# Output stage and experts in one block, with three token tiles routed ahead of the fourth

**Trace summary.** One profiled execution on the slowest core, in us unless ns is written; L12 is line 12 of the kernel. 1 busy time (PEld: TensorE's weight loads), 2 busy tenths in 40 slices (PEclk: granted clock), 3 DMA queues, 4 the chain that ended last, 5 costly groups with the idle time before them and its releaser, 6 DMA issues.

```text
span 1916.6 us, 27482 instructions
## 1 busy us (share of the span) xinstructions
PE 1847.2 (96%) x9514; PEld 1501.7 (78%) x9514; DVE 1612.7 (84%) x1737; ACT 1144.0 (60%) x1147; POOL 324.2 (17%) x338
## 2 busy tenths in 40 slices
PE   7999999999999997999999999999999999999996
PEld 6877777876677976888888888888888888888884
DVE  6877677954568588899999999999999999999996
ACT  4423354334464323677777777777777777777773
POOL 2101110020263612411111111111111111111110
PEclk9999999999999998999999999999999999999999
DMA  8545444042001336999999999999999999999994
GB/s 241 164 147 186 154 166 179 23 117 60 1 4 47 97 135 238 312 354 393 394 398 388 399 397 385 394 386 388 394 382 397 392 386 387 399 386 392 381 378 138
DMA packets 176818, 525.12 MB, mean 274 GB/s; under 512 B 30754, under 2 KB 48242, under 8 KB 176754
## 3 DMA queue, kind: packets, MB, share of 16 engines
q1 hardware_dynamic: 152722, 457.48, 62.6%
q0 software_dynamic: 21952, 66.78, 12.0%
q10 hardware_dynamic: 2080, 0.01, 0.1%
HBM read 499.08 MB, written 25.15 MB: 274 GB/s over the span
## 4 chain that ended last, share of the span: by engine, by line
PE 59%; DVE 1%; DMA 1%; SPq 0%; issue 0%; POOL 0%; POOLq 0%; DVEq 0%
PE banks L3779 55%; PE banks L3767 3%; DMA bias_rows<-bias_parts 1%; PE banks L3773 1%; PE banks L3847 0%; DVE expert_weights L4127 0%; DVE x_tokens L4123 0%; PE banks L3868 0%; SPq L3536 0%; SPq L3638 0%; DVE x_tokens L4134 0%; PE banks L3905 0%; DVE h_mix L4149 0%; DVE less_mean L4125 0%; DVE inverse_root L4133 0%
## 5 line engine op out<-in xcount | busy, mean ns | idle before, releaser
L3918 DVE TENSOR_TENSOR weights_lo<-expert_weights,weights_hi 128x2048 fp32r<-128x2048 f32 x384 | 877.1, 2288 | 67.3 <-ACT weights_hi L4165 64.2
L4165 ACT ACTIVATE weights_hi<-expert_weights 128x2048 fp32r<-128x2048 f32 x384 | 738.9, 1926 | 267.1 <-PE banks L3779 266.4
L3779 PE MATMUL banks<-weights_hi,rows_hi 128*128 128x512 f32 x1024 | 319.6, 393 | 0.0
L3779 PE MATMUL banks<-weights_hi,rows_lo 128*128 128x512 f32 x1024 | 315.9, 390 | 0.0
L3779 PE MATMUL banks<-weights_lo,rows_hi 128*128 128x512 f32 x1024 | 274.6, 390 | 0.0
L3779 PEld LDWEIGHTS banks<-weights_hi,rows_hi 128*128 128x128 f32 x1024 | 190.0, 188 | 45.1 <-issue 7.3
L3779 PEld LDWEIGHTS banks<-weights_hi,rows_lo 128*128 128x128 f32 x1024 | 192.5, 188 | 40.6
L3779 PEld LDWEIGHTS banks<-weights_lo,rows_hi 128*128 128x128 f32 x1024 | 192.8, 188 | 40.2
L3779 PE MATMUL banks<-weights_hi,u_hi 128*128 128x512 f32 x512 | 161.0, 396 | 0.0
L3779 PE MATMUL banks<-weights_hi,u_lo 128*128 128x512 f32 x512 | 157.9, 390 | 0.0
L3779 PE MATMUL banks<-weights_lo,u_hi 128*128 128x512 f32 x512 | 136.9, 389 | 0.0
(11 more groups left out here) (623 smaller groups left out, 2623.8 us busy)
## 6 DMA issues: line engine op xcount, KB each, us to landing
expert_weights<-in_exp_w SPq DMA_DIRECT2D x384, 1024.0 KB, 10.4
enter_rows<-in_ada_w POOLq DMA_DIRECT2D x24, 1024.0 KB, 6.6
w_in_landing<-in_w_in SPq DMA_DIRECT2D x16, 384.0 KB, 3.5
second_landing<-in_w_in SPq DMA_DIRECT2D x12, 512.0 KB, 3.7
x_tokens<-in_x SPq DMA_DIRECT2D x8, 512.0 KB, 6.5
w_in_landing<-in_w_in SPq DMA_DIRECT2D x8, 512.0 KB, 3.7
rwkv_room<-in_w_o SPq DMA_DIRECT2D x8, 512.0 KB, 7.1
w_in_landing<-in_w_in SPq DMA_DIRECT2D x12, 256.0 KB, 4.8
```

The costliest lines, as they stand in the source:

```text
L3779: last = nc.tensor.matmul(c.banks[:, bank + n, :], left[:, 2 * q + kk, :], right[:, q, kk * FF + n * 512:kk * FF + (n + 1) * 512], start=s ...
L3918: nc.vector.tensor_tensor(w_lo[:, ch % SPLIT, :], c.raw[:, ch % RAW if place is None else place, :], w_hi[:, ch % SPLIT, :], ALU.subtract) ...
L4165: nc.scalar.activation(w_hi[:, ch % SPLIT, :], c.raw[:, ch % RAW if place is None else place, :], ACT.Copy).then_inc(hi_ready.sem, 1)
```

**Old kernel.**

| What | Before |
|---|---|
| median of 3 runs | 1919.93 us (1918.13 to 1920.98) |
| the profiled execution's own time | 1918.26 us |
| its span in the trace | 1916.6 us |
| PE busy | 1847.2 us (96%) |
| DVE busy | 1612.7 us (84%) |
| ACT busy | 1144.0 us (60%) |
| PE in the steady loop, 829 to 865 us | 36.00 of 36.00 us, granted clock 1.00 |
| PE from 728 to 740 us | 8.61 of 12.00 us, granted clock 0.91 |
| PE from 740 to 760 us | 11.75 of 20.00 us, granted clock 0.71 |
| PE from 784 to 793 us | 8.41 of 9.00 us, granted clock 1.00 |

**Computes.**

```python
logits = (ht @ router_w + router_b).astype(jnp.float32)      # 512 x 32
top_val, top_idx = lax.top_k(logits, TOP_K)                   # TOP_K = 4
gates = jax.nn.softmax(top_val, axis=-1)
...
def expert_block(args):                                       # blocks of 128 slots
    idx, e = args
    u = clamped_swiglu(h_pad[idx] @ w1[e] + b1[e])            # w1: 1024 x 2048
    return u @ w2[e] + b2[e]                                  # w2: 1024 x 1024
...
y = jnp.zeros((t + 1, d), jnp.float32).at[slot_tok].add(
    y_slots.reshape(n_slots, d).astype(jnp.float32) * slot_gate[:, None])
```

**Change tried.** The output stage's arrays and instructions become part of the experts' block (`leaving` returns one function for each engine), and the experts' large arrays are laid over those of the output stage. Expert 0's weights are loaded once the last projection has been made. Routing, counting and row picking take a range of tiles: 0 to 2 first, then 3. Expert 0's rows go to banks 0 and 1 instead of 4 and 5. Ranks over capacity are kept in `over` instead of `rank`. The gates, the slots and expert 1's one-hot rows are made between or behind the chunks of expert 0, and the gates are turned by `PE` behind expert 0's first layer instead of ahead of the row picking.

```diff
 @block.sync
+                store_rows, store_sums = leave["sync"](sp)
+                sp.wait_ge(ids_made.sem, 1)
+                sp.wait_ge(leave["products"].sem, 2 * TT)
                 for k in range(2):
                     load_expert_chunk(c, A, sp, 0, k, first_place(k))
...
                 bias_1(0)
+                store_rows(TT - 1)
+                store_sums(TT - 2)
+                store_sums(TT - 1)
...
 @block.tensor
-                count_members()
+                score = leave["tensor"](pe)
+                count_members(slice(0, TT - 1))
+                score(TT - 1)
+                pe.wait_ge(own_hot.sem, 1)
+                first_rows(0, first_bank, range(TT - 1), range(0, DT // 2))
+                count_members(slice(TT - 1, TT + 1))
+                first_rows(0, first_bank, range(TT - 1), range(DT // 2, DT))
+                pe.wait_ge(own_hot.sem, 2)
+                first_rows(0, first_bank, range(TT - 1, TT), range(0, DT // 2))
+                first_rows(0, first_bank, range(TT - 1, TT), range(DT // 2, DT))
+
+                pe.sem_inc(y_taken.sem, 1)
+                pe.wait_ge(c.pool_ready.sem, c.pool_ready.at(1))
+                first_layer(0, 0, False)
                 turn_gates()
-                first_rows(0, turned_bank)
-
-                pe.sem_inc(y_taken.sem, 1)
-                first_layer(0, 0, False)
+                pe.wait_ge(own_hot.sem, 3)
+                first_rows(1, second_bank, range(TT), range(0, DT // 2))
+                first_rows(1, second_bank, range(TT), range(DT // 2, DT))
                 pe.wait_ge(gates_copied.sem, 1)
-                first_rows(1, second_bank)
                 pe.wait_ge(u_ready.sem, 2)
                 turn(first_u, turned_u)
...
 @block.vector
-                route()
-                weigh()
-                own_rows()
+                centre_x, scale_x = leave["vector"](dve)
+                route(range(0, TT - 1))
+                centre_x(TT - 2)
+                take_ranks(range(0, TT - 1), 1)
+                own_rows(0, range(0, TT - 1))
+                scale_x(TT - 2)
+                route(range(TT - 1, TT))
+                centre_x(TT - 1)
+                take_ranks(range(TT - 1, TT), 2)
+                own_rows(0, range(TT - 1, TT))
+                scale_x(TT - 1)
+                count_blocks()
+                low(0, 0, first_place(0))
+                low_first_rows(0, first_bank, 0)
+                low_first_rows(0, first_bank, 1)
+                low(1, 1, first_place(1))
+                low(2, 2, first_place(2))
                 place()
-                low(0, 0, first_place(0))
-                low_first_rows(0, turned_bank, 0)
-                low(1, 1, first_place(1))
-                low_first_rows(0, turned_bank, 1)
-                for k in range(2, 7):
-                    low(k, k, first_place(k))
+                low(3, 3, first_place(3))
+                low(4, 4, first_place(4))
+                gate_values()
+                assign_slots()
+                low(5, 5, first_place(5))
+                low(6, 6, first_place(6))
                 linear(0, 0, 0)
                 low(7, 7, first_place(7))
-                dve.wait_ge(c.rows_stored.sem, 16 * TT)
+                dve.wait_ge(c.sums_stored.sem, 16 * TT)
+                own_rows(1, range(TT))
+                gates_by_expert()
                 product(0, 0, False, first_u)
...
 @block.scalar
+                leave["scalar"](act)
+                act.wait_ge(ids_made.sem, 1)
+                exponents(range(0, TT - 1))
+                act.wait_ge(scored.sem, 2)
+                high(0, 0, landed(0, 0), False, first_place(0))
+                exponents(range(TT - 1, TT))
+                high(1, 1, landed(1, 0), False, first_place(1))
+                high_first_rows(0, first_bank, 0)
+                high_first_rows(0, first_bank, 1)
+                for k in range(2, 8):
+                    high(k, k, landed(k, 0), k >= SPLIT, first_place(k))
                 act.wait_ge(gates_turned.sem, 1)
-                nc.scalar.activation(gates_T[:], c.banks[:, 7, 0:P], ACT.Copy).then_inc(gates_copied.sem, 1)
-                for k in range(8):
-                    high(k, k, landed(k, 0), k >= SPLIT, first_place(k))
-                    if k in (1, 2):
-                        high_first_rows(0, turned_bank, k - 1)
+                nc.scalar.activation(gates_T[:], c.banks[:, 4, 0:P], ACT.Copy).then_inc(gates_copied.sem, 1)
                 silu(0, 0, False)
                 s0 = first_chunk(1)
                 for k in range(3):
```

More of the change, by code:

```diff
@@ L1834, in joined, with sb @@
-    return [s.sem for s in signals] + [s.sem for s in ahead["landed"]] + ([] if entering else [w_hi.sem, y_turned.sem, y_hi.sem])
+    ctx = ExitStack() if entering else before["arrays"]
+    def sb(what, shape, dt=F32):
+        return ctx.enter_context(nc.sbuf_tensor(name + "_" + what, shape, dt))
+    if entering:
+        assert nc.sbuf_base == ahead["base"]
+        yT = sb("yT_parts", [P, 2, DT, SEQ], F32R)
+        high = sb("w_high", [P, OUT, 2, 512], F32R)
+        assert nc.sbuf_base == ahead["offset"]
+        low = sb("w_low", [P, OUT, 2, 512], F32R)
+        rest = nc.alloc_sbuf_tensor_at("enter_w_landing", [P, OUT - early, 2, 512], F32, offset=ahead["offset"] + early * 2 * RSLOT)
+        latent_landing = sb("latent_w_landing", [P, pieces - OUT, 2, MLA_IN])
+        landing = lambda n: ahead["place"][:, n] if n < early else rest[:, n - early] if n < OUT else latent_landing[:, n - OUT]
+    else:
+        low = ahead["at"]("w_low", [P, OUT, 2, 512], 0)
+        yT, high = ahead["yT"], ahead["high"]
+        landing = lambda n: ahead["places"][n]
@@ new lines, in joined, with on_gpsimd @@
+    part = lambda n, r: low[:, n % OUT] if r else high[:, slot[n % OUT]]
+    stats, mv = sb("stats", [P, TT, 2, 6]), sb("mean_variance", [P, TT, 2])
+    ms, s_col = sb("square_sums", [P, TT, 2]), sb("inverse_roots", [P, TT])
+    spare = after["lat"][:].rearrange("p t n -> p (t n)")[:, 0:D] if entering else sb("spare_row", [P, D])[:]
+    junk = spare
+    def on_gpsimd(pool):
+        nc.clear_and_free_semaphores(done_with)
+        if not entering:
+            for i, row_of in enumerate(before["rows"]):
+                pool.dma_start(vec[:, i, :], over_partitions(row_of, D)).then_inc(rows_in.sem, 16)
+            for dst, src in before["final"]:
+                pool.dma_start(dst, src).then_inc(c.final_loaded.sem, 16)
@@ new lines, in on_sync, with load, store_rows, store_sums @@
+    def on_sync(sp):
+        def load(n):
+            kp = n % 4
+            src = ahead["sources"][n] if n < OUT else after["weights"][:, 2 * kp:2 * kp + 2, 0:MLA_IN]
+            sp.dma_start(landing(n), src).then_inc(landed[n].sem, 16)
+        for n in range(early, pieces):
+            load(n)
+            if n < early + TT:
+                t = n - early
+                sp.dma_start(c.x[:, t, :], before["x"][:, t, :]).then_inc(x_in[t].sem, 16)
+        if entering:
+            ahead_of = after["under_way"]
+            sp.wait_ge(products.sem, 2 * TT)
+            for n in range(4):
+                sp.dma_start(ahead_of["place"](n), ahead_of["piece"](n)).then_inc(ahead_of["landed"][n].sem, 16)
+        if not entering:
+            for dst, src in after["loads"]:
+                sp.dma_start(dst, src).then_inc(router_in.sem, 16)
+            def store_rows(t):
+                sp.wait_ge(made.sem, 2 * t + 2)
+                sp.dma_start(after["rows"][:, t, :], h[:, t, :]).then_inc(c.rows_stored.sem, 16)
+            def store_sums(t):
+                sp.wait_ge(kept.sem, t + 1)
+                sp.dma_start(after["sums"][:, t, :], c.x[:, t, :]).then_inc(c.sums_stored.sem, 16)
+            store_rows(0)
+            store_rows(1)
+            store_sums(0)
+            store_rows(2)
+            store_sums(1)
+            return store_rows, store_sums
@@ new lines, in on_tensor, with turn_y, project, turn_h @@
+    def on_tensor(pe):
+        def turn_y(f):
+            for t in range(TT):
+                last = nc.tensor.transpose(c.banks[:, y_bank[f], tile(t)], h[:, t, tile(f)], c.ident[:])
+            last.then_inc(y_turned.sem, 1)
+        def project(t):
+            for n in range(2):
+                bank = c.banks[:, 2 * (t % 2) + n, :]
+                if t >= 2:
+                    pe.wait_ge(taken.sem, 2 * (t - 2) + n + 1)
+                for kp in range(4):
+                    if t == 0:
+                        pe.wait_ge(w_lo.sem, 4 * n + kp + 1)
+                        pe.wait_ge(y_lo.sem, 2 * kp + 2)
+                    for kk in range(2):
+                        k = 2 * kp + kk
+                        for p, r in ((0, 1), (0, 0), (1, 0)):
+                            last = nc.tensor.matmul(bank, yT[:, p, k, tile(t)], part(4 * n + kp, r)[:, kk, :],
+                                                    start=(k == 0 and r == 1), stop=(k == DT - 1 and p == 1))
```

(262 more changed lines are left out.)

538 lines of the change are left out of this document (131 added, 407 removed).

**Effect.** New time over old: 1.0042, so close to no change.

| What | Before | After |
|---|---|---|
| median of 9 runs each, side by side | 1919.93 us (1918.13 to 1924.31) | 1928.5 us (1924.59 to 1932.61) |
| ratio after to before, 95% interval | | 1.0042 (1.0028 to 1.0055) |
| the profiled execution's own time, and its span | 1918.26 us, 1916.6 us | 1928.50 us, 1926.6 us |
| PE busy | 1847.2 us | 1857.3 us |
| PE from 740 to 760 us, granted clock | 11.75 of 20.00 us, 0.71 | 17.36 of 20.00 us, 0.76 |

The change makes the kernel slower, by 8.6 us in the median. The timeline of PE after the change shows the two ends of the stretch; its columns are those of the earlier trace rows. Line 1614 is the turning of tile 2 behind the last projection (727.44 before), line 1641 the router's logits, line 3835 the bias that opens a first layer, line 3841 a first layer's products, line 3921 the turning of the gates, and line 3829 a turning of rows.

A forecast was written before the change was run, and what follows sets the result against it. The stretch from the last projection to the experts' loop was taken as bound by a chain, not PE's work. A 7.1 us gain, a 9.3 us loss (sum +2.2) and about 1 us of lower clock gave 1923 us, range 1915 to 1928.

The forecast's parts named there:

- The loss: From expert 0's first layer's end to expert 1's start: about 18 us against 8.7, silu waiting behind the gates' copy; loses 9.3 us.
- the gain: Start of expert 0's first layer: earlier loads free it from the bias rows, so it starts about 7.1 us earlier.
- the cost of the lower clock: Ahead of expert 1: PE idling longer there may cost about 1 us at the lower clock.
- The remark on the late slots: Slots on the way to expert 2's gather: assigned some 13 us later, leaving that gather little slack.
- The way to faster: Ahead of expert 1: silu waits only briefly or expert 1's chunks catch up, most of 7.1 us stays; 1913 us, faster 0.22.

**Why the prediction was right on the direction, and too low on the size.**

The forecast was 1923 us, 3 us slower, as a gain of 7.1 us at the start of expert 0's first layer, a loss of 9.3 us at the start of expert 1's, and about 1 us at the lower clock. The time is 1928.5 us, 8.6 us slower, and 0.5 us above the upper end of the range (1928). The loss came out as forecast; the gain was sized too high and the cost of the lower clock too low.

**The main cause: the gates' turning was put behind expert 0's first layer, and ACT waits for it ahead of silu.** This was the step on the loss, and it held, size included. ACT, which ran silu 7.4 us ahead of that layer's end before, now idles 9.0 us until PE has turned the gates and runs silu 1.9 us behind the end; PE then waits 5.8 us for what is made of it. From the end of expert 0's first layer to expert 1's first layer the changed kernel takes 17.67 us and the one before 8.76. The loss is 8.9 us, against 9.3 forecast. Putting only this order into the kernel before, with separate blocks, all tiles routed at once and early slots, gave the same gap, 17.68 us, and 1931.8 us against 1919.7.

**The step that failed is the size of the gain: 4.6 us in place of 7.1.** The sum had expert 0's first layer start 7.1 us earlier, with PE's steps as long as in the trace of the kernel before. The order came out as it said: the bias rows no longer held the start, and the last low part of expert 0's rows did. But two of PE's steps were longer. The 48 logits matmuls of the first three tiles took 6.29 us in place of 5.44, and the 16 of the last tile 3.60 in place of 1.94. The granted clock from 728 to 740 us, where the 48 stand, was 0.79 against 0.91. The two steps make 2.5 us, as much as the whole shortfall, and they are on the path: the routing of three tiles waits for the 48, and the picking of rows stands behind the 16 on PE.

For the 16 the change is not the reason. The kernel before with nothing changed but its slots, assigned later, runs this stretch in its old order, and its trace has the longer step too. The first row is from the kernel before, the second from that one:

```profile
735.49 1.94 PE L1639 MATMUL banks<-router_w,hT 128*128 128x32 f32 x16 [0.83 <-ACT hT L1695]
736.26 3.60 PE L1639 MATMUL banks<-router_w,hT 128*128 128x32 f32 x16 [0.78 <-ACT hT L1695]
```

The 16 took 3.60 us in all six other traces, with and without the change, so the sum took its price from the one trace that had the short step. In the old order the longer step cost little: the two traces that have it start expert 0's first layer 32.95 and 33.12 us behind the turning of tile 2, against 32.47, where the start had still waited 2.74 us for the bias rows. The 48 went with the order: 5.44 to 5.58 us in the three traces of the old one and 6.29 to 7.66 in the four of the new one, and in the two slowest of these the gain was 2.9 us. Why the clock falls earlier there is open.

**The lower clock ahead of expert 1 was under-sized.** The sum put about 1 us on PE idling longer there. PE idles 5.8 and 2.5 us, and then the first chunk of expert 1 takes 4.5 us (799.60 to 804.11) in place of 2.9 (792.86 to 795.72): 1.65 us more. In it a pair of matmuls of 512 columns starts every 0.85 us and in the next chunk every 0.46, and the granted clock was 0.86 from 793 to 829 us. The two spacings, nearly two to one, fit the two levels, 1.2 and 2.4 GHz. The Trainium skill's page "TensorE: Matmul & The Clock Gate", in "Part 1: The HAM clock gate", states that the array runs at half rate or at full rate and nothing between; the trace agrees, by these 0.85 and 0.46 us.

**The remark on the late slots named a real risk, but not its size.** The prediction had the slots assigned some 13 us later, with little slack left for the gather of expert 2's rows, which needs them. Their scatter began 17 us later (771.45 against 754.69 us), and in the traced execution the gather still landed 8.5 us before PE wanted it. Part of that room came from silu's delay, which held PE up by 5.4 us (17.67 us against 12.24 with silu put back). With silu put back ahead and nothing else, the median stayed at 1927.8 us, with times from 1918.8 to 1937.2, and in a traced execution of 1934.5 us PE waited 13.0 us for that gather. The late slots alone, in the kernel before, cost 17 us (1938.1 against 1920.9), with a wait of 14.1 us.

**The way to faster that the prediction named did not come about.** It had most of the 7.1 us stay if silu did not wait for long. With silu ahead and the slots early too, the time was 1923.2 us against 1920.9, still slower (ratio 1.0014, 1.0005 to 1.0023). In its trace the gain at expert 0's start was 2.9 us, the gap to expert 1 was 12.2 us, 3.4 more than before, and the first chunk of expert 1 still ran at the lower rate, 5.3 us in place of 2.9. With silu alone put back, DVE shows no idle time between the low parts ahead of expert 1 and takes the linear half 5.5 us behind the layer's end in place of 1.7. The likely reason is the routing work that the change put between the chunks (two rows of it, 1.11 and 1.10 us, stand right ahead of the product); no run took that work away, so it is argued and not shown.

The sum of the stretch in the traces of the two kernels is +6.2 us up to the turning of expert 2's rows: -4.6, +8.9, and +1.9 from expert 1's start to that turning, most of it the half-clock chunk. The traces differ by 10.0 us, 1.4 more than the medians. Of the rest, 2.2 us lie ahead of the turning of tile 2, where no step of the change lies, and the same mark lay between 725.6 and 729.8 us in the five traces of the experiments, with and without the change. The last 1.6 us come behind the expert loop. Whether the median has a part of these is open.

**What to carry to other kernels.**

When work is moved out of a chain to fill a later stretch, follow each moved piece to its consumer on every engine's queue: here one small copy ahead of silu cost 8.9 us, and the assigning of the slots, off PE's path before, cost 17 us by itself when it was made late, through the scatter and the gather behind it. Price a moved step at both levels of the clock when one trace is all there is: the same 16 matmuls took 1.94 us in one trace and 3.60 in six. And check what one delay hides: taking away the visible wait alone gave nothing in the median here, because a second one stood behind it.

**What was not expected of the hardware.**

The same gather of 128 rows, issued at the same point of the same kernel (812.59 and 812.85 us), landed 4.7 us later in one execution and 15.8 in another, beside 1 MB weight loads on the 16 DMA engines. GpSimd's row for its issue was 1.01 us in the one and 7.29 in the other. The rows of the two executions, first the quick one (line 3796 is the gather, line 3995 a low part of a weight chunk):

```profile
812.59 1.01 POOL L3796 DMA_INDIRECT h_mix<-h_rows,block_tokens  x1 [4.70 <-DMA block_tokens<-slot_pairs]
813.99 6.68 DVE L3995 TENSOR_TENSOR weights_lo<-expert_weights,weights_hi 128x2048 fp32r<-128x2048 f32 x3
```

```profile
812.57 6.67 DVE L3995 TENSOR_TENSOR weights_lo<-expert_weights,weights_hi 128x2048 fp32r<-128x2048 f32 x3
812.85 7.29 POOL L3796 DMA_INDIRECT h_mix<-h_rows,block_tokens  x1 [5.79 <-DMA block_tokens<-slot_pairs]
```

In the quick one the row was over before DVE began three low parts in a row; in the other it stood beside them and ended 0.9 us behind them (820.14 against 819.24). In five other traces this gather's row also began beside low parts on DVE, and it ended 0.9 us behind the last of the run in each. No run moved these low parts, so that DVE holds the row is read from these times and not tested, and rows of the scatter beside such a run sometimes ended behind its first low part. What makes the rest of the time, 3.7 us from the row's end to the landing in the one and 8.5 in the other, is open. In the kernel before with late slots the gather took 14.1 us, 4.57 of them in its row, and PE waited through all of it.
